# VectorE's scaling of a softmax item stands behind its copy of the turned item before; differential norms a step later; other steps in the branches

**Profile.** The page is one execution under the profiler, slowest core; times in us unless marked ns, Lnnn a source line. Parts: engine busy times, 40 slices in busy tenths (PEclk is TensorE's granted clock), DMA queues, the critical chain, the costliest instruction groups (busy, mean ns, idle before and its releaser), DMA issues.

```text
span 1911.1 us, 35923 instructions
## 1 busy us (share of the span) xinstructions
PE 1856.2 (97%) x15266; PEld 1768.1 (93%) x15266; DVE 1224.2 (64%) x1951; ACT 1034.0 (54%) x1842; POOL 57.2 (3%) x53
## 2 busy tenths in 40 slices
PE   7999999999999999999999999999999998899999
PEld 7879999998979999999998878999999987799999
DVE  5765876557775866457666477765456665777643
ACT  5455565446455665355645656654346456566542
POOL 0020000000020000000000000000000000000000
PEclk9999999999999999999999999999999999999999
DMA  9434455556424555444332233444444322345543
GB/s 339 152 110 152 159 203 205 192 199 227 151 93 155 192 185 218 177 177 155 132 111 90 87 111 136 174 177 177 172 161 153 111 100 78 111 155 180 196 177 133
DMA packets 46095, 303.95 MB, mean 159 GB/s; under 512 B 6384, under 2 KB 9200, under 8 KB 9712
## 3 DMA queue, kind: packets, MB, share of 16 engines
q1 hardware_dynamic: 43568, 291.23, 42.1%
q10 hardware_dynamic: 2368, 10.43, 1.4%
HBM read 300.03 MB, written 1.05 MB: 158 GB/s over the span
## 4 chain that ended last, share of the span: by engine, by line
PE 74%; DVE 13%; ACT 7%; issue 4%; DMA 1%; ACTq 0%; SPq 0%; DVEq 0%
PE ps L995 65%; DVE units_lo L1928 5%; ACT units_hi L1508 2%; PE ps L1393 2%; DMA raw_units<-in_stream 1%; ACT e L1666 1%; PE ps L1261 1%; PE ps L1267 1%; ACT e L1819 1%; PE ps L1361 1%; PE ps L1308 1%; DVE sums L1939 1%; PE ps L1333 1%; DVE merge L2027 0%; DVE small L2140 0%
## 5 line engine op out<-in xcount | busy, mean ns | idle before, releaser
L1928 DVE TENSOR_TENSOR units_lo<-raw_units,units_hi 128x1024 fp32r<-128x1024 f32 (+2 forms) x548 | 661.7, 1220 | 107.2 <-ACT units_hi L1508 106.0
L1508 ACT ACTIVATE units_hi<-raw_units 128x1024 fp32r<-128x1024 f32 (+2 forms) x548 | 557.6, 1040 | 142.3 <-PE ps L995 130.6
L995 PE MATMUL ps<-h_hi,units_hi 128*128 128x256 f32 (+1 forms) x2512 | 392.5, 289 | 16.7 <-ACT units_hi L1508 11.2
L995 PE MATMUL ps<-h_hi,units_lo 128*128 128x256 f32 (+1 forms) x2512 | 378.1, 283 | 3.7 <-DVE units_lo L1928 3.4
L995 PE MATMUL ps<-h_lo,units_hi 128*128 128x256 f32 (+1 forms) x2512 | 375.7, 283 | 1.1 <-POOL h_lo L2452 1.1
L995 PEld LDWEIGHTS ps<-h_hi,units_hi 128*128 128x128 f32 x2512 | 334.0, 188 | 30.8 <-ACT units_hi L1508 11.5
L995 PEld LDWEIGHTS ps<-h_hi,units_lo 128*128 128x128 f32 x2512 | 332.7, 188 | 6.4 <-DVE units_lo L1928 5.9
L995 PEld LDWEIGHTS ps<-h_lo,units_hi 128*128 128x128 f32 x2512 | 332.1, 188 | 1.7 <-POOL h_lo L2452 1.5
L995 PE MATMUL ps<-ff_hi,units_hi 128*128 128x256 f32 (+1 forms) x1024 | 141.0, 280 | 0.0
L995 PE MATMUL ps<-ff_hi,units_lo 128*128 128x256 f32 (+1 forms) x1024 | 141.0, 280 | 0.0
L995 PE MATMUL ps<-ff_lo,units_hi 128*128 128x256 f32 (+1 forms) x1024 | 141.0, 280 | 0.0
(11 more groups left out here) (396 smaller groups left out, 2273.7 us busy)
## 6 DMA issues: line engine op xcount, KB each, us to landing
raw_units<-in_stream SPq DMA_DIRECT2D x274, 1024.0 KB, 4.8
w_k<-in_w ACTq DMA_DIRECT2D x4, 1024.0 KB, 6.6
w_v<-in_w ACTq DMA_DIRECT2D x4, 1024.0 KB, 8.1
consts<-in_consts SPq DMA_DIRECT2D x1, 1072.0 KB, 7.8
x_res<-in_x SPq DMA_DIRECT2D x2, 512.0 KB, 5.5
out_x<-x_res SPq DMA_DIRECT2D x8, 128.0 KB, 5.3
consts<-in_consts ACTq DMA_DIRECT2D x1, 928.0 KB, 7.9
merge<-merge ACTq DMA_DIRECT2D x8, 68.2 KB, 2.3
```

Of the source, the lines that this page charges most:

```text
L995: i = matmul(out, stationary, moving, start=start and at == 0, stop=stop and at == len(passes) - 1, skip_group_check=True)
L1508: i = activation(m.hi[:, slot, cols], m.raw[:, u % NRAW, cols], ACT.Copy)
L1928: i = tt(m.lo[:, slot, cols], m.raw[:, u % NRAW, cols], m.hi[:, slot, cols].bitcast(F32), ALU.subtract)
```

**Starting point.**

| what | value |
|---|---|
| time, median of 3 runs (lowest to highest) | 1918.24 us (1917.71 to 1918.69) |
| the profiled execution's own time, and its span | 1912.48 us, 1911.1 us |
| busy in the span: TensorE matmuls, weight loads | 1856.2 us (97%), 1768.1 us (93%) |
| busy: VectorE, ScalarE, GpSimd | 1224.2 us (64%), 1034.0 us (54%), 57.2 us (3%) |
| chain of waits: TensorE, VectorE, ScalarE, issue | 74%, 13%, 7%, 4% |
| TensorE's first wait, for the first high part of weights | 11.2 us |
| splitting on VectorE, 548 halves | 661.7 us, 1220 ns each |
| splitting on ScalarE, 548 halves | 557.6 us, 1040 ns each |
| mean granted TensorE clock | 0.998 of full speed |

**Task.**

```python
def masked_softmax(s, mask):
    s = jnp.where(mask, s, MASK_VALUE)
    m = jnp.max(s, axis=-1, keepdims=True)
    e = jnp.exp(s - m) * mask
    return e / jnp.maximum(jnp.sum(e, axis=-1, keepdims=True), 1e-30)
...
        out_a = _softmax_attention(q, k, v_mla, MLA_QK ** -0.5)
        out_b = _stick_breaking_attention(_heads(sb_q, SB_HEADS), _heads(sb_k, SB_HEADS),
                                          _heads(sb_v, SB_HEADS))
...
        p1 = _masked_softmax(_scores(q1b, k1, scale), mask)
        p2 = _masked_softmax(_scores(q2b, k2, scale), mask)
        w = p1 - lam * p2
        return jnp.einsum('bhqk,bhkd->bhqd', w.astype(v.dtype), v)
...
        o_c = _rmsnorm(o_c.reshape(b, p_len, DIFF_HEADS, DIFF_V_DIM), diff_out_norm_g[layer])
        out_c = (o_c * (1.0 - lam_init)).reshape(b, p_len, DIFF_OUT)
        gates = jax.nn.sigmoid(gate_logits + gate_b[layer]).reshape(b, p_len, N_BRANCHES, d)
        merged = (gates[:, :, 0] * (out_a @ wb_a.T)
                  + gates[:, :, 1] * (out_b @ wb_b.T)
                  + gates[:, :, 2] * (out_c @ wb_c.T))
```

**Modification.** The slot of the scores loses its second half on VectorE (sums, factors, scaling), which becomes a slot of its own, `scale`, behind apply and turn in the same step, for all three kinds of softmax; TensorE, ScalarE and GpSimd have nothing in this slot. A differential norm is put one step later than before. `rope_square` of the differential part moves into the step of `clear_keys`, and the step it had is gone; the last layer (`first_query(layer)` is not 0 there) has a pause more behind the last latent item and one before the last norm. Among the products of the branches the filler is called at 3, 5 and 7 in each branch. In the stick-breaking sums the matmuls of the high and the low part on the same columns stand next to each other.

```diff
@@ -716,6 +716,8 @@
                 self.put(f"{name}_apply", layer, k - 2, *items[k - 2])
             if 1 <= k <= len(items):
                 self.put(f"{name}_turn", layer, k - 1, *items[k - 1])
+            if k < len(items):
+                self.put(f"{name}_scale", layer, k, *items[k])
             yield
             if k in pauses:
                 if pauses[k]:
@@ -799,7 +801,7 @@
                         self.put("tables")
                         self.hold = False
                     self.product(p, {0: (0,), 1: (1,)}.get(c, ()), [("mix", layer, k)] if branch == 2 else (), ends=c == 3)
-                    if k in ((3, 4, 5, 7), (3, 5, 7), (5, 7))[branch]:
+                    if k in (3, 5, 7):
                         self.fill()
             u += 2
             self.o_busy = False
@@ -832,13 +834,12 @@
             yield
         yield
         self.put("clear_keys", layer, "mla")
+        self.put("rope_square", layer, "diff", 0)
         items = [(None, 2)] if first_query(layer) == 0 else []
         items += [(g, t) for g in range(4) for t in (1, 0)]
-        yield from self.pipeline("mla", layer, items)
+        yield from self.pipeline("mla", layer, items, {len(items): ()} if first_query(layer) else {})
         self.finished = 1
 
-        self.put("rope_square", layer, "diff", 0)
-        yield
         for n in range(4):
             self.put("rope_norm", layer, "diff", n)
             if n < 3:
@@ -866,16 +867,20 @@
                 g, t = items[k - 2]
                 self.put("diff_apply", layer, k - 2, g, t)
                 if t == 0:
-                    waiting.append(g)
+                    waiting.append((g, k))
             if 1 <= k <= len(items):
                 self.put("diff_turn", layer, k - 1, *items[k - 1])
+            if k < len(items):
+                self.put("diff_scale", layer, k, *items[k])
             yield
-            if waiting:
+            if waiting and (k - waiting[0][1] or k == len(items) + 1):
                 while self.o_busy:
                     yield
-                self.put("diff_norm", layer, waiting.pop(0))
+                self.put("diff_norm", layer, waiting.pop(0)[0])
+        if first_query(layer):
+            yield
         while waiting:
-            self.put("diff_norm", layer, waiting.pop(0))
+            self.put("diff_norm", layer, waiting.pop(0)[0])
         self.finished = 3
 
     def program(self):
@@ -1395,20 +1400,18 @@
 
         for half in range(2):
             z = ps[:, SB_ + half, :]
-            for sp in (m.sp_hi, m.sp_lo):
-                s0, s1 = sp[:, half, :SEQ], sp[:, half, SEQ:384]
-                add(z[:, :SEQ], m.suffix_r[:, :], s0)
-                add(z[:, SEQ:384], m.suffix_r[:, :], s1)
-                add(z[:, 128:SEQ], m.minus_r[:, :], s1)
+            for out, ones, cols in ((slice(0, SEQ), m.suffix_r, slice(0, SEQ)), (slice(SEQ, 384), m.suffix_r, slice(SEQ, 384)),
+                                    (slice(128, SEQ), m.minus_r, slice(SEQ, 384))):
+                for sp in (m.sp_hi, m.sp_lo):
+                    add(z[:, out], ones[:, :], sp[:, half, cols])
             add(z[:, :128], m.ident_b[:, :], m.strict_b[:, :])
             i = add(z[:, SEQ:384], m.ident_b[:, :], m.strict_b[:, :])
         i.then_inc(*s.suffixed((layer, p, 0)))
         for half in range(2):
             z = ps[:META, TB_ + half, :]
-            for sp in (m.sp_hi, m.sp_lo):
-                s0, s1 = sp[:, half, :SEQ], sp[:, half, SEQ:384]
-                add(z[:, META:TOK2], m.minus_r[:, :META], s0)
-                add(z[:, META + 128:TOK2], m.minus_r[:, :META], s1)
+            for first, cols in ((META, slice(0, SEQ)), (META + 128, slice(SEQ, 384))):
+                for sp in (m.sp_hi, m.sp_lo):
+                    add(z[:, first:TOK2], m.minus_r[:, :META], sp[:, half, cols])
         for half in range(2):
             z = ps[:META, TB_ + half, :]
             i = add(z[:, q0:TOK2], m.const("suffix")[:META, :META], spm[:, half, q0:])
...
@@ -2101,13 +2104,12 @@
 
     def nsa_scores(layer, n, kind, t, br, pair):
         event, e = ("nsa", layer, n), m.e1[:, n % 2, :]
-        negated, sums, f = (m.small1[:, n % 2, a, :] for a in range(3))
+        negated = m.small1[:, n % 2, 0, :]
         yield from vec.wait_ge(s.scored, event)
         if kind == "cmp":
             scores = ps[:, SB_:SB_ + 2, 0:64].rearrange("p g (j n) -> p g j n", j=4)
             ev = e[:, :128].rearrange("p (h n) -> p h n", h=8)
             neg = m.const("cmp_neg")[:, 16 * t:16 * t + 16].unsqueeze(1).unsqueeze(1).to_broadcast([128, 2, 4, 16])
-            ok = m.const("cmp_01")[:, 16 * t:16 * t + 16].unsqueeze(1).to_broadcast([128, 8, 16])
             over = lambda z: z.unsqueeze(2).to_broadcast([128, 8, 16])
             yield from vec.wait_ge(s.first_in, "consts")
             if n >= 2:
@@ -2118,7 +2120,18 @@
             nc.vector.reduce_max(negated, ev, AX, negate=True).then_inc(*vec.stepped())
             vec.own()
             tt(ev, ev, over(negated), ALU.add).then_inc(*s.maxed(event))
-            yield from vec.wait_ge(s.exped, event)
+            return
+        seen, heads = 128 * (t + 1), 8 // (t + 1)
+        scores = ps[:, SB_:SB_ + 2, :].rearrange("p b c -> p (b c)").rearrange("p (j l) -> p j l", j=heads)
+        nc.vector.reduce_max(negated[:, :heads], scores, AX, negate=True).then_inc(*s.maxed(event))
+
+    def nsa_scale(layer, n, kind, t, br, pair):
+        event, e = ("nsa", layer, n), m.e1[:, n % 2, :]
+        sums, f = (m.small1[:, n % 2, a, :] for a in (1, 2))
+        yield from vec.wait_ge(s.exped, event)
+        if kind == "cmp":
+            ev = e[:, :128].rearrange("p (h n) -> p h n", h=8)
+            ok = m.const("cmp_01")[:, 16 * t:16 * t + 16].unsqueeze(1).to_broadcast([128, 8, 16])
             tt(ev, ev, ok, ALU.mult).then_inc(*vec.stepped())
             vec.own()
             nc.vector.reduce_sum(sums, ev, AX).then_inc(*vec.stepped())
@@ -2130,15 +2143,12 @@
             yield from vec.wait_ge(s.small_v, ("gate", layer))
             tt(f, f, m.gate1[:, t, 0:8], ALU.mult).then_inc(*vec.stepped())
             vec.own()
-            tt(ev, ev, over(f), ALU.mult).then_inc(*s.scaled_v(event))
+            tt(ev, ev, f.unsqueeze(2).to_broadcast([128, 8, 16]), ALU.mult).then_inc(*s.scaled_v(event))
             return
         seen, heads = 128 * (t + 1), 8 // (t + 1)
-        scores = ps[:, SB_:SB_ + 2, :].rearrange("p b c -> p (b c)").rearrange("p (j l) -> p j l", j=heads)
         ev = e.rearrange("p (j l) -> p j l", j=heads)
         gates = m.gate1[:, t, (1 + br) * 8:(1 + br) * 8 + 8].rearrange("p (g j) -> p g j", g=2)
         gates = gates[:, :, 2 * pair:2 * pair + heads // 2]
-        nc.vector.reduce_max(negated[:, :heads], scores, AX, negate=True).then_inc(*s.maxed(event))
-        yield from vec.wait_ge(s.exped, event)
         nc.vector.reciprocal(f[:, :heads], sums[:, :heads]).then_inc(*vec.stepped())
         vec.own()
...
@@ -2284,17 +2294,29 @@
         e, _, _, width = softmax_memory(m, name)
         event = (name, layer, k)
         yield from vec.wait_ge(s.scored, event)
-        if width == 1:
-            yield from vec.wait_ge(s.small_v, ("neg_lam", layer))
         if t == 2:
             scores = ps[:META, SB_:SB_ + 2, :64].rearrange("p s (g k) -> p s g k", g=4)
             ev = e[:META, k % 2, :, :64].rearrange("p s (g k) -> p s g k", g=4)
-            negated, sums, f = (m.small2[:META, k % 2, c, :].rearrange("p (s g) -> p s g", s=2) for c in range(3))
+            negated = m.small2[:META, k % 2, 0, :].rearrange("p (s g) -> p s g", s=2)
             over = lambda z: z.unsqueeze(3).to_broadcast([META, 2, 4, META])
             nc.vector.reduce_max(negated, scores, AX, negate=True).then_inc(*vec.stepped())
             vec.own()
             tt(ev, scores, over(negated), ALU.add).then_inc(*s.small_v(("shifted", *event)))
-            yield from vec.wait_ge(s.exped, event)
+            return
+        rows, seen = TILES2[t][1], sum(TILES2[t])
+        negated = m.small2[:rows, k % 2, 0, :2]
+        nc.vector.reduce_max(negated, ps[:rows, SB_:SB_ + 2, :seen], AX, negate=True).then_inc(*s.maxed(event))
+
+    def softmax_scale(name, layer, k, g, t):
+        e, _, _, width = softmax_memory(m, name)
+        event = (name, layer, k)
+        if width == 1:
+            yield from vec.wait_ge(s.small_v, ("neg_lam", layer))
+        yield from vec.wait_ge(s.exped, event)
+        if t == 2:
+            ev = e[:META, k % 2, :, :64].rearrange("p s (g k) -> p s g k", g=4)
+            sums, f = (m.small2[:META, k % 2, c, :].rearrange("p (s g) -> p s g", s=2) for c in (1, 2))
+            over = lambda z: z.unsqueeze(3).to_broadcast([META, 2, 4, META])
             nc.vector.reduce_sum(sums, ev, AX).then_inc(*vec.stepped())
             vec.own()
             nc.vector.reciprocal(f, sums).then_inc(*vec.stepped())
@@ -2310,9 +2332,7 @@
             return
```

(11 more changed lines are left out.)

**Forecast.** TensorE was taken to bound the kernel (busy 1856.2 of 1911.1 us). A little over a third of 14.9 us of touched waits, 5.5 us, gained: 1918.2 - 5.5 = 1912.7 us, range 1906 to 1919.5 us.

**After the run.** The kernel now needs 1.1% less time.

The changed kernel took 1897.07 us (median of four executions, 1895.93 to 1901.95), the kernel before 1918.24 us: a ratio of 0.9893, with a 95% interval of 0.9876 to 0.9910. Run again later against 17 executions of the kernel before, it took 1897.64 us, ratio 0.9899 (0.9880 to 0.9917). It is faster by 20 to 21 us, nearly four times what was forecast.

A forecast was written before the change was run, and what follows sets the result against it.

The forecast's parts named there:

- where the slot acts: TensorE's waits around the attention steps: those for VectorE's copies, with 3.9 us for gate evictions, 14.9 us, can be regained.
- its strongest rival: Scaling behind the copy delays next items' transposes: 0.35 us on some 50 items, 17.5 us, giving 1930 us; slower by >0.2%: 0.12.
- a little over a third of the 14.9 us: TensorE's touched waits for VectorE's copies and gate evictions: this share, 5.5 us, is taken as gained.
- Its own bound of 2.3 us: First layers: a copy, and an eviction behind it, comes up to 2.3 us (27.8/12) sooner; longest touched wait 1.8 us.
- 43.9 us of stall over 28 items: VectorE stands still awaiting ScalarE's exponentials: 27.8 us over 12 first-layer items, 16.1 us over 16 of the second.
- the 7.2 us ahead of the stick-breaking sums stay: TensorE's wait before these sums is unchanged: both matmul orders wait for both halves, and their number is the same.
- only dealt out otherwise: Products and fillers among the steps are merely redistributed; no gain was put on this.
- the count of steps: By the prediction's count, no step is left without a product in either order.
- the norm: Differential norm a step later finds its squares ready but needs the bank the next copy frees; part of its 5.1 us stays.

**Why the prediction was right in direction and wrong in size.**

**The main cause.** The kernel became 20 to 21 us faster. At level clock (a fit of time against the granted clock over 110 executions, read at full clock) the whole change is worth 14.4 us, and the largest part is the new slot: alone it took the kernel to 1908.81 us (ratio 0.9963, 0.9949 to 0.9977), 8.5 us at level clock; in its profile TensorE's idle time fell by 8.0 us. VectorE works through its slots strictly in order, and before the change everything behind an item's scaling stood still with it while ScalarE made the exponentials. After it the copy of the item before goes first; in the item looked at it starts 4.1 us sooner, and the scaling 0.2 us later. TensorE's waits for these copies (5.1 us ahead of the differential norms, 2.8 us ahead of the softmax products, 3.1 us ahead of the compressed ones) came down to 1.3 us in all, counting what was left for ScalarE's copy. Without the later norms the rest of the change is worth 12.7 us, so on top of the slot the steps and the order of the sums add 4.2 us (12.7 - 8.5), and the later norms 1.7 us (14.4 - 12.7). The rest, some 5 to 7 us, goes with TensorE's clock: 0.9986 on average in the kernel after, 0.9951 in the one before, at 1.4 us for each 0.001 that is 4.9 us.

The places fit. Lined up product by product, the profiled execution of the kernel after is 4.2 us ahead of the one before behind the first two layers, where only the slot changed, 10.5 us behind the third and 16.7 us behind the last.

The Trainium skill says in "PSUM — Partial Sum Buffer", section "Engine vs sequencer instructions", that VectorE's queue is strict FIFO. The timeline of before agrees: a copy whose transposes TensorE had made by 92.5 us started at 99.43 us, behind a wait of 2.97 us that was not its own.

**Right: where the slot acts, and its strongest rival.** The prediction took TensorE's waits for VectorE's copies as what can be regained. It named the danger that the scaling, now behind the copy, makes the next transposes late, at up to 17.5 us. That did not come: 0.2 us on the item looked at, and no wait of transposes grew; only the waits for exponentials ahead of later scores grew, from 0.9 to 3.1 us.

**Wrong: "a little over a third of the 14.9 us".** This is the largest error: the sum had 5.5 us for the slot and the norms, and at level clock they gave 10.2 us (8.5 + 1.7). Of 14.9 us of waits (5.1, 2.8, 3.1 and 3.9 us for evictions of gates) 10.2 us went: the copies' 11.0 us became 1.3 us and the gates' 3.9 us became 3.4 us. The longest single wait was 1.8 us, and the copies came 2.3 to 5.0 us sooner in the first layers and 0.5 to 3.6 us in the third layer's differential part, so most waits had to go whole. The prediction made this comparison itself and then discounted it without a row that asked for it. Its own bound of 2.3 us was the mean stall of VectorE over the first layers' items; it left out the factors and the scaling, 1.3 us on that item (98.11 to 99.43 us), which now also come behind the copy. It also counted 43.9 us of stall over 28 items, where 16 more items, those of latent attention, stall for 17.0 us; no wait of TensorE for their copies is in the profile of before, so this changes the count and not the sum.

**Wrong: "the 7.2 us ahead of the stick-breaking sums stay".** They stay when only the order of the sums is changed: that alone gave a ratio of 1.0000 (0.9987 to 1.0012). But the prediction looked at the sums and put the steps, "only dealt out otherwise", at nothing: the count of steps was right and told nothing of what each stands beside. A product of a branch has half the matmuls of a gate's product. Which products stand between the stick-breaking scores and their sums decides how much of the chain of exponential, logarithm, high and low part TensorE can cover. In the last layer two short ones stood there and TensorE waited 3.6 us; after the change four do, and it waits 2.4 us, between the third and the fourth, for an eviction. With the steps alone the wait ahead of the sums was 3.2 us, the waits for merged evictions rose from 0.9 to 4.8 us, a gate's eviction of 1.8 us was no longer waited for, and the kernel took 1912.25 us (ratio 0.9971, 0.9960 to 0.9983), 3.6 us less at level clock.

**Half right: the norm.** That part of its wait would stay came true with the later norms alone (5.1 to 2.5 us). With the slot alone 4.7 us stayed, now for ScalarE's copy. Only both together left 0.9 us.

**Missing: the clock.** The prediction had no term for it, though the profiled execution of before lay 5.8 us under the timed median, and its trace has two stretches of 3.4 us at half clock. The timed executions of before ran at 0.991 to 0.998, with times from 1911.8 us at 0.998 to 1923.8 us at 0.991. The clock fell in the stick-breaking sums, once behind a wait of 1.9 us and once behind one of 3.6 us, where TensorE had just worked 1.56 of 5 us. That the changed kernel falls less often is measured (1.0 in four of eight executions; never above 0.998 in the 48 timed ones of the kernel before). Which part does it is not settled: the slot alone ran at 0.9952 on average and the steps alone at 0.9966, but the three kernels with both ran at 0.9970 to 0.9986. The order of the sums alone does not do it (0.9952). That smaller holes in TensorE's work are the reason is only argued, and they are not the whole of it: the same kernel, run again, was profiled with the same holes (3.2 us ahead of the sums, 4.5 us for merged evictions) and yet had 13.7 us at half clock in these parts. "TensorE: Matmul & The Clock Gate" of the Trainium skill, section "What's actually happening", has the clock at one of two levels, half or full, set by how busy TensorE has lately been; the two levels agree with the traces here, which show 0.5 and 1.0 and nothing between.

The steps that failed, then: the share of the touched waits, 5.5 us where 10.2 us came; the steps at nothing, where 4.2 us came; and the clock at nothing, where 4.9 us came.

**What to carry to other kernels.**

On an engine that keeps strictly to its order, never let a stage of one item that waits for another engine stand ahead of work of the item before that is ready: split the slot at the wait. When the longest wait is shorter than the time by which its releaser moves up, count the whole wait as gained, unless another engine's work ends close behind: with the slot alone ScalarE's copy kept 4.7 of the 5.1 us ahead of the norms. And when a plan deals out steps between products, ask what each step now stands beside and how long those products are, since a wait covered by two long products is not covered by two short ones.

**What the runs showed of the hardware.**

Part of this kernel's time, which TensorE bounds, goes with the granted clock of the single execution: the kernel before, unchanged, took from 1911.77 us (clock 0.998) to 1923.81 us (0.991), 0.6%, twice the 5.9 us that the steps and the norms are worth on top of the slot. Several effects of 3 to 4 us could only be told apart by reading the clock of every execution beside its time. By the fit, effects of single parts do not add up either: the steps alone and the norms alone gave 3.6 and 3.5 us, but with the order of the sums, itself worth nothing, 4.1 us together; and put on top of the slot they gave 5.9 us. TensorE's idle time in the single profiles says otherwise for the first of these: 2.4 us less with the steps, 2.9 us less with the norms and 5.4 us less with both and the order. Which is right is open.
